# A fourth pair of split buffers for the expert weights, each split one tile further ahead

## The chip, the cores and the metric

The kernel runs on one core of a Trainium2 chip (trn2). The metric is the device time of one execution in microseconds. A core has TensorE (matmuls), VectorE (DVE in the rows), ScalarE (ACT), GpSimd (POOL), SyncE (SP), which here starts the weight loads, and 16 DMA engines.

## The reference, cut to what matters

Two layers over 256 tokens of width 1024. Each has a mixer (retention, a state-space part and stick-breaking attention) and a feed-forward part; the first layer's is dense, the second's has 8 experts of which each token takes 2. All is float32.

```python
def swiglu(h, wg, wu, wd):
    a = jnp.einsum('bsd,df->bsf', h, wg)
    b = jnp.einsum('bsd,df->bsf', h, wu)
    return jnp.einsum('bsf,fd->bsd', jax.nn.silu(a) * b, wd)

def moe_swiglu(h, router_w, wg, wu, wd):
    logits = jnp.einsum('bsd,de->bse', h, router_w).astype(jnp.float32)
    top_val, top_idx = lax.top_k(logits, TOP_K)
    gates = jax.nn.softmax(top_val, axis=-1)
    combine = jnp.sum(jax.nn.one_hot(top_idx, N_EXPERTS, dtype=jnp.float32) * gates[..., None], axis=-2)
    out = jnp.zeros_like(h)
    for e in range(N_EXPERTS):
        out = out + combine[..., e:e + 1].astype(h.dtype) * swiglu(h, wg[e], wu[e], wd[e])
    return out
```

D_FF is 3584, so an expert's weights are 3 x 1024 x 3584 floats, 42 MB, and the eight make 336 of the 414 weight tiles that the kernel loads.

## The kernel before

**Tiles and splits.** Every weight comes as a tile of 128 partitions x 2048 floats (1 MB) into one of six slots of `raw`. TensorE multiplies in the fp32r format, and float32 accuracy is kept by three passes (`passes`, lines 1103 to 1105): hi x hi, lo x hi and hi x lo, with hi the rounded value and lo the rest. So each weight tile is split: ScalarE copies `raw` to `w_hi` (line 396), VectorE subtracts `w_hi` from `raw` and writes `w_lo` (line 687). There are three pairs of `w_hi`/`w_lo` (`SPL = 3`). Tile g goes to slot g % 6 and pair g % 3.

**The chain of semaphores.** SyncE loads tile g when the slot's former tile g - 6 has been split (`lo_ready`). ScalarE splits g when it has landed and when `split_used >= g - 2`, that is, when TensorE has used the tiles up to g - 3, whose pair it takes. VectorE waits for `hi_ready`, TensorE for `lo_ready` of its tile and counts `split_used` up behind the last matmul of a tile.

**The expert stage.** The stage works on items: an item is an expert with up to 128 of its tokens, gathered by matmuls with one-hot matrices (`gather_fill`). An item has 7 chunks of 512 hidden columns and a chunk six tiles: two for gate, two for up, two for down. The code goes by pairs of items (`pair(p, more)`), 84 tiles and 14 passes, in a hardware loop, the last pair behind it. Pass k of a pair does, on TensorE: gate of chunk k (tiles 6k - 2 and 6k - 1), in passes 1 and 8 a scatter (lines 1345, 1346) that adds the former item's result, the four transposes of the former chunk's product (line 1371), up of chunk k (tiles 6k and 6k + 1), and down of the former chunk (tiles 6k + 2 and 6k + 3). Beside it ScalarE does its splits, the evacuation of the transposes to `s2T_hi` (`evac_sT`, line 541), the silu (line 548) and, in passes 1 and 8, `take_y` (`y_hi`, line 536); VectorE does the other halves: `s2T_lo` (line 700), the gate product (`gate_times_up`, line 972), `y_lo` (line 954), the addition to `x` (line 948). In pass 10 it also makes the one-hot matrices of the next pair (`select`, lines 931 and 936), and between passes 13 and 14 the gather of the next pair runs (TensorE line 1327, ScalarE 518, VectorE 941). The order on each engine is the order in which the code is written; an engine's queue is strictly in turn. In pass k the splits 6k - 1, 6k and 6k + 1 stand ahead of `evac_sT(k)` and `silu(k)`, and 6k + 2 to 6k + 4 behind them.

**Memory.** `scr` holds scratch of the mixers and, in the feed-forward stages, `silu_g`, `s_act` and `h2T` (the transposed input of the router). The buffers of the mixers (`qkr`, `xbc`, ..., `xtok`) are given back at line 153 and their memory is taken again by `h_hi`, `h_lo`, `y_hi`, `y_lo`, `sel` and `selT`, which only the expert stage uses.

## Time and profile before

| | |
|---|---|
| runs, us | 1576.01, 1576.54, 1578.43; median 1576.54 |
| the profiled execution's own time, us | 1578.47 |
| its span, first to last instruction, us | 1576.7 |
| mean granted clock of TensorE | 0.984 |
| TensorE: matmuls busy, us | 1538.7 (98%) |
| TensorE: weight loads busy, us | 1264.5 (80%) |
| VectorE busy, us | 1196.2 (76%) |
| ScalarE busy, us | 974.9 (62%) |
| splits on VectorE, line 687 | 414, mean 2270 ns, 934.3 us |
| splits on ScalarE, line 396 | 414, mean 1902 ns, 780.6 us |
| loads of expert weights | 336 of 1024 KB, median 6.2 to 7.3 us to land |

The span is what the trace covers; the time of the execution has 1.8 us more around it. Busy time is the time in which an engine has an instruction drawn, and a matmul's drawn time overlaps the next one's start. PEld is TensorE's loading of stationary operands, which runs beside the matmuls. In the rows `L687` is line 687 of the kernel, `w_lo<-raw,w_hi` is what is written and read, and the bracket at the end is how long the engine had been idle and what ended that.

### The profile page before, as it was taken

The numbers are of one execution on the slowest core, as the hardware profiler recorded it, in microseconds if no ns is written. First come the engines' busy times: TensorE is split into PE (matmuls) and PEld (weight loads), VectorE is DVE, ScalarE is ACT, GpSimd is POOL, SyncE is SP. The second block draws the span as 40 slices with busy tenths as digits, with TensorE's granted clock in tenths as the row PEclk, the third lists the DMA queues.
The fourth block names the chain that finished last, engine by engine and source line by source line (L and its number), as shares of the span: only waits on it lengthen the run. The fifth ranks groups of instructions, "written<-read, shape, count | busy, mean of one in ns | idle before, by whom it ended". The sixth has DMA issues, their size and how long they took to land.

```text
span 1576.7 us, 19513 instructions
## 1 busy us (share of the span) xinstructions
PE 1538.7 (98%) x7486; PEld 1264.5 (80%) x7486; DVE 1196.2 (76%) x877; ACT 974.9 (62%) x740; POOL 11.1 (1%) x26
## 2 busy tenths in 40 slices
PE   6999999999999999999999999999999999999996
PEld 5988788887898768888787888887888888888885
DVE  3767545544476668889888889988889988988896
ACT  3564443333456557776766777766777776777774
POOL 2000000000000000000000000000000000000000
PEclk8999999999999999999999999999999999999998
DMA  9434455554434439999999999998999998999992
GB/s 314 148 122 134 157 201 182 191 186 134 157 112 146 134 126 344 374 370 362 361 321 340 369 369 356 364 357 320 364 363 363 357 370 322 354 370 369 356 373 93
DMA packets 188473, 437.74 MB, mean 278 GB/s; under 512 B 7216, under 2 KB 11360, under 8 KB 188272
## 3 DMA queue, kind: packets, MB, share of 16 engines
q1 hardware_dynamic: 186768, 432.50, 76.7%
q0 software_dynamic: 1056, 2.19, 0.8%
q10 hardware_dynamic: 576, 1.97, 0.4%
q8 instruction: 58, 0.95, 0.2%
q14 instruction: 15, 0.12, 0.0%
HBM read 435.59 MB, written 1.05 MB: 277 GB/s over the span
## 4 chain that ended last, share of the span: by engine, by line
PE 88%; DVE 6%; ACT 3%; issue 2%; DMA 1%; DVEq 0%; ACTq 0%
PE ps L1103 27%; PE ps L1105 26%; PE ps L1104 26%; DVE w_lo L687 3%; PE ps L1371 2%; ACT w_hi L396 1%; PE ps L1327 1%; DMA raw<-in_w_in_dram 1%; PE ps L1345 1%; DVE hm L681 1%; PE ps L1098 1%; PE ps L1215 1%; PE ps L1346 1%; PE ps L1496 0%; PE ps L1146 0%
## 5 line engine op out<-in xcount | busy, mean ns | idle before, releaser
L687 DVE TENSOR_TENSOR w_lo<-raw,w_hi 128x2048 fp32r<-128x2048 f32 (+1 forms) x414 | 934.3, 2270 | 253.2 <-ACT w_hi L396 251.9
L396 ACT ACTIVATE w_hi<-raw 128x2048 fp32r<-128x2048 f32 (+1 forms) x414 | 780.6, 1902 | 326.2 <-PE ps L1105 319.6
L1103 PE MATMUL ps<-w_hi,aT_hi 128*128 128x512 f32 (+2 forms) x1312 | 512.6, 391 | 4.4 <-issue 2.8
L1105 PE MATMUL ps<-w_hi,aT_lo 128*128 128x512 f32 (+2 forms) x1312 | 505.2, 385 | 0.0
L1104 PE MATMUL ps<-w_lo,aT_hi 128*128 128x512 f32 (+2 forms) x1312 | 504.5, 384 | 0.0
L1103 PEld LDWEIGHTS ps<-w_hi,aT_hi 128*128 128x128 f32 x1312 | 247.7, 189 | 57.4 <-issue 5.4
L1105 PEld LDWEIGHTS ps<-w_hi,aT_lo 128*128 128x128 f32 x1312 | 247.4, 189 | 50.1
L1104 PEld LDWEIGHTS ps<-w_lo,aT_hi 128*128 128x128 f32 x1312 | 247.9, 189 | 46.7
L1103 PE MATMUL ps<-w_hi,s2T_hi 128*128 128x512 f32 x560 | 222.4, 397 | 1.6 <-DVE s2T_lo L700 1.6
L1105 PE MATMUL ps<-w_hi,s2T_lo 128*128 128x512 f32 x560 | 218.4, 390 | 0.0
L1104 PE MATMUL ps<-w_lo,s2T_hi 128*128 128x512 f32 x560 | 218.3, 390 | 0.0
L1103 PEld LDWEIGHTS ps<-w_hi,s2T_hi 128*128 128x128 f32 x560 | 105.1, 188 | 36.6 <-issue 14.2
L1105 PEld LDWEIGHTS ps<-w_hi,s2T_lo 128*128 128x128 f32 x560 | 105.1, 188 | 22.4
L1104 PEld LDWEIGHTS ps<-w_lo,s2T_hi 128*128 128x128 f32 x560 | 105.2, 188 | 20.2
L541 ACT ACTIVATE s2T_hi<-ps 128x512 fp32r<-128x512 f32 x56 | 33.6, 600 | 79.1 <-PE ps L1371 79.1
L1103 PE MATMUL ps<-aT_hi,w_hi 128*128 128x256 f32 x224 | 67.6, 302 | 8.9 <-DVE w_lo L687 8.7
L700 DVE TENSOR_TENSOR s2T_lo<-ps,s2T_hi 128x512 fp32r<-128x512 f32 (+1 forms) x63 | 46.9, 745 | 26.5 <-ACT s2T_hi L613 24.5
L1104 PE MATMUL ps<-aT_lo,w_hi 128*128 128x256 f32 x224 | 66.3, 296 | 0.0
L1105 PE MATMUL ps<-aT_hi,w_lo 128*128 128x256 f32 x224 | 66.2, 296 | 0.0
L1103 PEld LDWEIGHTS ps<-aT_hi,w_hi 128*128 128x128 f32 x224 | 46.1, 206 | 10.0 <-issue 9.1
L1104 PEld LDWEIGHTS ps<-aT_lo,w_hi 128*128 128x128 f32 x224 | 46.1, 206 | 0.1
L1105 PEld LDWEIGHTS ps<-aT_hi,w_lo 128*128 128x128 f32 x224 | 46.0, 205 | 0.0
(249 smaller groups left out, 823.6 us busy)
## 6 DMA issues: line engine op xcount, KB each, us to landing
raw<-in_moe_w_gate_dram SPq DMA_DIRECT2D x112, 1024.0 KB, 7.2
raw<-in_moe_w_up_dram SPq DMA_DIRECT2D x112, 1024.0 KB, 7.3
raw<-in_moe_w_down_dram SPq DMA_DIRECT2D x112, 1024.0 KB, 6.2
raw<-in_w_in_dram SPq DMA_DIRECT2D x20, 1024.0 KB, 5.6
raw<-in_ffn_w_gate_dram SPq DMA_DIRECT2D x14, 1024.0 KB, 5.0
raw<-in_ffn_w_up_dram SPq DMA_DIRECT2D x14, 1024.0 KB, 5.1
raw<-in_ffn_w_down_dram SPq DMA_DIRECT2D x14, 1024.0 KB, 4.8
raw<-in_w_out_dram SPq DMA_DIRECT2D x8, 1024.0 KB, 5.0
```

What stands on the lines that cost most here:

```text
L396: nc.scalar.activation(w_hi[:, slot % SPL, 0:n], raw[:, slot, 0:n], ACT.Copy).then_inc(hi_ready, 1)
L541: nc.scalar.activation(s2T_hi[:, 0:4, :].rearrange("p a b -> p (a b)"), ps[:, 2, :], ACT.Copy)\
L681: V.scalar_tensor_tensor(hm[:, b, :], x[:, b, :], sm(1)[:, 2 + b:3 + b], normw, ALU.mult, ALU.mult)\
L687: V.tensor_tensor(w_lo[:, slot % SPL, 0:n], raw[:, slot, 0:n], w_hi[:, slot % SPL, 0:n].bitcast(F32), ALU.subtract).then_inc(lo_ready[slot ...
L700: return V.tensor_tensor(dst.rearrange("p a b -> p (a b)"), src, hi.rearrange("p a b -> p (a b)").bitcast(F32), ALU.subtract)
L1098: mm(ps[:, bank, :], zeros[:], zeros[:, 0:1].to_broadcast([P, 512]), start=True, stop=True, skip_group_check=True)
L1103: mm(out, lhs_hi, rhs_hi, start=start, stop=False, skip_group_check=True)
L1104: mm(out, lhs_hi, rhs_lo, start=False, stop=False, skip_group_check=True)
L1105: return mm(out, lhs_lo, rhs_hi, start=False, stop=stop, skip_group_check=True)
L1215: ins = mm(ps[:, 4 + 2 * g + hh // 2, (hh % 2) * T:(hh % 2) * T + T], cst[0:SH, C_ID + h:C_ID + h + 1].to_broadcast([SH, P]), csT, start=T ...
L1327: ins = mm(ps[:, 5 + fill % 3, (k % 2) * 256:(k % 2) * 256 + 256], part[:, b, k * P:(k + 1) * P], sel[:, b, 1:3, :].rearrange("p e s -> p ...
L1371: ins = nc.tensor.transpose(ps[:, 2, j * P:(j + 1) * P], s_act[:, j * P:(j + 1) * P], ident)
```

## The change

There is a fourth pair, `w4_hi`/`w4_lo`, used in the expert stage alone. Tile number `pos` of a pair of items goes to buffer pair `pos % 4` (`moe_hi`, `moe_lo`); 84 is divisible by four, so this holds over all pairs of items. From the stage's fifth tile on a split waits for `split_used >= g - 3`, that is, for the tiles up to g - 4; the fourth tile (index 3), the first in the new pair, waits for none. In pass k the splits 6k, 6k + 1 and 6k + 2 stand ahead of `evac_sT` and 6k + 3 to 6k + 5 behind it. `scr` moves into the mixers' part of the memory, `h2T` gets a place of its own there that is given back after routing, and `silu_g` and `s_act` become buffers of their own.

```diff
@@ -48,6 +48,7 @@
 EPS = 1e-6
 SC = 384
 RAW, SPL = 6, 3
+MSPL = 4
 SUB = 2048
 MIX_SUBS, ITEM_SUBS = 18, 6 * FC
 MIX_BASE = [0, MIX_SUBS + ITEM_SUBS]
@@ -126,7 +127,6 @@
         s2T_lo = sb("s2T_lo", [P, NB * 4, P], F32R)
         cst = sb("cst", [P, C_ALL])
         bqk = sb("bqk", [P, 4, T])
-        scr = sb("scr", [P, 3, 4 * SC])
         prm_rows = sb("prm_rows", [PRM, LAYERS, P])
         prm = sb("prm", [P, PRM])
         heads8 = sb("heads8", [P, LAYERS, 3, SH])
@@ -142,6 +142,7 @@
         def mix(name, shape):
             return mixing.enter_context(nc.sbuf_tensor(name, shape, F32))
 
+        scr = mix("scr", [P, 3, 4 * SC])
         qkr = mix("qkr", [P, 4 * SC])
         xbc = mix("xbc", [P, XT, T + TAPS - 1])
         cv = mix("cv", [P, XT, T])
@@ -152,6 +153,14 @@
         xtok = mix("xtok", [P, NB, SH * HD])
         mixing.close()
 
+        routing = ExitStack()
+        h2T = routing.enter_context(nc.sbuf_tensor("h2T", [P, 2 * KD, P], F32))
+        routing.close()
+
+        w4_hi = sb("w4_hi", [P, 1, SUB], F32R)
+        w4_lo = sb("w4_lo", [P, 1, SUB], F32R)
+        silu_g = sb("silu_g", [P, 512])[:]
+        s_act = sb("s_act", [P, 512])[:]
         h_hi = sb("h_hi", [P, NB, D], F32R)
         h_lo = sb("h_lo", [P, NB, D], F32R)
         y_hi = sb("y_hi", [P, D], F32R)
@@ -173,9 +182,7 @@
         cvf = cv[:].rearrange("p a b -> p (a b)")
         xbf = xbc[:].rearrange("p a b -> p (a b)")[:, 0:4 * SC]
 
-        silu_g, s_act = flat[:, 0:512], flat[:, 512:1024]
         silu_g2, s_act2 = flat[:, 0:1024], flat[:, 1024:2048]
-        h2T = flat[:, 0:2048].rearrange("p (k t) -> p k t", k=2 * KD)
 
         def sm(i, n=16):
             return small[:, i, 0:n]
@@ -232,6 +239,14 @@
         def at(pos):
             return pos % 6, pos // 6
 
+        def moe_hi(pos):
+            return w_hi[:, pos % MSPL, :] if pos % MSPL < SPL else w4_hi[:, 0, :]
+
+
+        def moe_lo(pos):
+            return w_lo[:, pos % MSPL, :] if pos % MSPL < SPL else w4_lo[:, 0, :]
+
+
         def pair_view(aT, q):
             return aT[:].rearrange("p (e k) s -> p k e s", e=2)[:, 2 * q:2 * q + 2]
 
@@ -522,6 +537,12 @@
                 nc.scalar.activation(selT[:].rearrange("p i b s -> p (i b s)"), ps[:, 7, :], ACT.Copy)\
                     .then_inc(selT_ready, 1)
 
+            def moe_split(g, pos, slot, rnd):
+
+                act.wait_ge(landed[slot], (rnd + 1) * 16)
+                act.wait_ge(split_used, g - (MSPL - 1))
+                nc.scalar.activation(moe_hi(pos), raw[:, slot, :], ACT.Copy).then_inc(hi_ready, 1)
+
             def pair(p, more):
 
                 g0 = MOE_BASE + p * (6 * PAIR)
...
@@ -548,32 +569,33 @@
                     nc.scalar.activation(silu_g, ps[:, 0, :], ACT.Silu).then_inc(silu_done, 1)
 
                 for k in range(1, PAIR):
-                    sp_(6 * k - 1)
                     sp_(6 * k)
                     if k in (1, FC + 1):
                         act.wait_ge(split_used, g0 + 6 * k - 2)
                         take_y()
                     sp_(6 * k + 1)
+                    sp_(6 * k + 2)
                     evac_sT(k)
                     silu(k)
-                    sp_(6 * k + 2)
                     sp_(6 * k + 3)
                     sp_(6 * k + 4)
+                    if more or k < PAIR - 1:
+                        sp_(6 * k + 5)
                 k = PAIR
                 if more:
                     gather_hi(p + 1, 0)
                     gather_hi(p + 1, 1)
                     gather_hi(p + 1, 2)
-                    sp_(6 * k - 1)
+                    sp_(6 * k)
                     gather_hi(p + 1, 3)
                     sel_transposed(p + 1)
-                    sp_(6 * k)
                     sp_(6 * k + 1)
+                    sp_(6 * k + 2)
                     evac_sT(k)
                     silu(k)
-                    sp_(6 * k + 2)
                     sp_(6 * k + 3)
                     sp_(6 * k + 4)
+                    sp_(6 * k + 5)
                 else:
                     sp_(6 * k - 1)
                     sel_transposed(p + 1)
@@ -588,11 +610,13 @@
                     gather_hi(0, q)
                 sel_transposed(0)
                 split(g0 + 2, 2, r0)
-                split(g0 + 3, 3, r0)
+                act.wait_ge(landed[3], (r0 + 1) * 16)
+                nc.scalar.activation(moe_hi(3), raw[:, 3, :], ACT.Copy).then_inc(hi_ready, 1)
                 act.wait_ge(s_ready, FC)
                 act.wait_ge(split_used, g0 + 2)
                 nc.scalar.activation(silu_g, ps[:, 0, :], ACT.Silu).then_inc(silu_done, 1)
-                split(g0 + 4, 4, r0)
+                moe_split(g0 + 4, 4, 4, r0)
+                moe_split(g0 + 5, 5, 5, r0)
                 act.wait_ge(y_zero, 1)
                 with act.Fori(0, last) as p:
                     pair(p, True)
@@ -953,13 +977,19 @@
                 dve.wait_ge(y_hi_ready, n + 1)
                 V.tensor_tensor(y_lo[:], banks(3, 5), y_hi[:].bitcast(F32), ALU.subtract).then_inc(y_lo_ready, 1)
 
+            def moe_split(g, pos):
+
+                dve.wait_ge(hi_ready, g + 1)
+                V.tensor_tensor(moe_lo(pos), raw[:, pos % 6, :], moe_hi(pos).bitcast(F32), ALU.subtract)\
+                    .then_inc(lo_ready[pos % 6], 1)
+
             def pair(p, more):
 
                 g0 = MOE_BASE + p * (6 * PAIR)
                 s0 = FC + p * PAIR
 
                 def lo(pos):
-                    split(g0 + pos, pos % 6)
+                    moe_split(g0 + pos, pos)
 
                 def evac_sT(k):
 
@@ -980,18 +1010,19 @@
                         add_y(2 * p + k // FC, 1, k // FC)
 
                 for k in range(1, PAIR):
-                    lo(6 * k - 1)
                     lo(6 * k)
                     if k in (1, FC + 1):
                         take_y_lo(2 * p + k // FC)
                     lo(6 * k + 1)
+                    lo(6 * k + 2)
                     evac_sT(k)
                     add_block0(k)
-                    lo(6 * k + 2)
                     lo(6 * k + 3)
                     lo(6 * k + 4)
                     gate_times_up(k)
                     add_block1(k)
+                    if more or k < PAIR - 1:
+                        lo(6 * k + 5)
                     if k == FC + 3:
                         dve.wait_ge(x_added, p * 4 + 4)
                         select(p + 1, True, range(3) if more else range(1))
@@ -1000,15 +1031,15 @@
                     gather_lo(p + 1, 0)
                     gather_lo(p + 1, 1)
                     gather_lo(p + 1, 2)
-                    lo(6 * k - 1)
+                    lo(6 * k)
                     gather_lo(p + 1, 3)
-                    lo(6 * k)
                     lo(6 * k + 1)
+                    lo(6 * k + 2)
                     evac_sT(k)
-                    lo(6 * k + 2)
                     lo(6 * k + 3)
                     lo(6 * k + 4)
                     gate_times_up(k)
+                    lo(6 * k + 5)
                 else:
                     lo(6 * k - 1)
                     evac_sT(k)
@@ -1023,8 +1054,9 @@
                 for q in range(4):
                     gather_lo(0, q)
                 split(g0 + 2, 2)
-                split(g0 + 3, 3)
-                split(g0 + 4, 4)
+                moe_split(g0 + 3, 3)
+                moe_split(g0 + 4, 4)
+                moe_split(g0 + 5, 5)
                 dve.wait_ge(silu_done, FC + 1)
                 dve.wait_ge(split_used, g0 + 4)
                 V.tensor_tensor(s_act, ps[:, 1, :], silu_g, ALU.mult).then_inc(s_ready, 1)
@@ -1347,9 +1379,9 @@
                              skip_group_check=True)
                 ins.then_inc(comb_psum, 1)
 
-            def moe_proj(bank, e, slot, rnd, half):
-                pe.wait_ge(lo_ready[slot], rnd)
-                hi, lo = win_view(w_hi, slot % SPL, 512), win_view(w_lo, slot % SPL, 512)
+            def moe_proj(bank, e, pos, rnd, half):
+                pe.wait_ge(lo_ready[pos % 6], rnd)
+                hi, lo = (a.rearrange("p (k n) -> p k n", k=4) for a in (moe_hi(pos), moe_lo(pos)))
                 for kk in range(4):
                     k = 4 * half + kk
                     ins = passes(ps[:, bank, :], aT_hi[:, KD * e + k, :], aT_lo[:, KD * e + k, :], hi[:, kk, :],
...
```

ScalarE at the start of the loop over pairs, before: `L396` is a split's first half, `y_hi` is `take_y`, `s2T_hi` is `evac_sT(1)`; the register and ISA rows prepare a wait.

```order
L395 ISA
L396 ACTIVATE w_hi<-raw 128x2048
L393 ISA
L395 REGISTER_ALU
L396 ACTIVATE w_hi<-raw 128x2048
L536 ACTIVATE y_hi<-ps 128x1024
L395 REGISTER_ALU
L396 ACTIVATE w_hi<-raw 128x2048
L540 REGISTER_ALU
L541 ACTIVATE s2T_hi<-ps 128x512
```

The same place of the changed kernel, where `L544` is a split's first half in the stage:

```order
L543 ISA
L544 ACTIVATE w_hi<-raw 128x2048
L574 REGISTER_ALU
L557 ACTIVATE y_hi<-ps 128x1024
L544 ACTIVATE w4_hi<-raw 128x2048
L543 REGISTER_ALU
L544 ACTIVATE w_hi<-raw 128x2048
L561 REGISTER_ALU
L562 ACTIVATE s2T_hi<-ps 128x512
```

Before, `y_hi` stood behind the splits of tiles 5 and 6; now it stands behind that of tile 6 alone, since tile 5 is split ahead of the loop. The evacuation has three splits ahead of it in both.

VectorE in the second pass, from the last split ahead of `evac_sT` (`s2T_lo`) to behind the gate product (`scr<-ps,scr`, later `s_act<-ps,silu_g`), before:

```order
L687 TENSOR_TENSOR w_lo<-raw,w_hi 128x2048
L700 TENSOR_TENSOR s2T_lo<-ps,s2T_hi 128x512
L686 REGISTER_ALU
L687 TENSOR_TENSOR w_lo<-raw,w_hi 128x2048
L686 REGISTER_ALU
L687 TENSOR_TENSOR w_lo<-raw,w_hi 128x2048
L686 REGISTER_ALU
L687 TENSOR_TENSOR w_lo<-raw,w_hi 128x2048
L970 REGISTER_ALU
L972 TENSOR_TENSOR scr<-ps,scr 128x512
```

The same place of the changed kernel:

```order
L983 TENSOR_TENSOR w_lo<-raw,w_hi 128x2048
L724 TENSOR_TENSOR s2T_lo<-ps,s2T_hi 128x512
L982 REGISTER_ALU
L983 TENSOR_TENSOR w4_lo<-raw,w4_hi 128x2048
L982 REGISTER_ALU
L983 TENSOR_TENSOR w_lo<-raw,w_hi 128x2048
L1000 REGISTER_ALU
L1002 TENSOR_TENSOR s_act<-ps,silu_g 128x512
L982 REGISTER_ALU
L983 TENSOR_TENSOR w_lo<-raw,w_hi 128x2048
```

The split in the first row was that of tile 6k + 1 and is now that of 6k + 2. Of the three splits behind the evacuation one now stands behind the gate product.

## Rows read from the trace of the kernel before

**Rows 1.** Busy time by window: engines, granted clock, DMA share, GB/s.
```profile
580.00:1560.00 980.00, 971.26 (x4386) 790.94 (x4385) 863.66 (x520) 698.83 (x467) 0.00 (x0) 1.00 0.97 351
640.00:700.00 60.00, 60.00 (x271) 48.80 (x270) 52.04 (x29) 44.22 (x30) 0.00 (x0) 1.00 1.02 373
850.00:855.00 5.00, 5.00 (x24) 4.14 (x23) 5.00 (x5) 3.40 (x3) 0.00 (x0) 1.00 1.02 399
```

**Rows 2.** Waits, 580 to 1560 us: us in total, times, longest us.
```profile
PEld ps L1103 <- issue: 17.9, 46, 2.0
...
PEld ps L1103 <- DVE w_lo L687: 3.0, 5, 1.1
PEld ps L1345 <- DVE y_lo L954: 3.0, 6, 0.7
...
PE ps L1327 <- DVE aT_lo L941: 2.7, 3, 0.9
```

**Rows 3.** Timeline of one pass: start us, us, instruction, idle before.
```profile
608.24 0.60 PE L1371 MATMUL ps<-cst,scr 128*128 128x128 f32 x4
...
609.85 3.72 ACT L396 ACTIVATE w_hi<-raw 128x2048 fp32r<-128x2048 f32 x2
...
611.20 0.39 PE L1105 MATMUL ps<-w_hi,aT_lo 128*128 128x512 f32 x1
...
611.80 2.29 DVE L687 TENSOR_TENSOR w_lo<-raw,w_hi 128x2048 fp32r<-128x2048 f32 x1 [1.24 <-ACT w_hi L396]
...
613.91 0.39 PE L1105 MATMUL ps<-w_hi,aT_lo 128*128 128x512 f32 x1
614.21 0.19 PEld L1103 LDWEIGHTS ps<-w_hi,s2T_hi 128*128 128x128 f32 x1 [0.33 <-issue]
614.24 0.47 PE L1103 MATMUL ps<-w_hi,s2T_hi 128*128 128x512 f32 x1
...
614.54 0.40 PE L1104 MATMUL ps<-w_lo,s2T_hi 128*128 128x512 f32 x1
...
625.22 0.60 PE L1371 MATMUL ps<-cst,scr 128*128 128x128 f32 x4
```

**Rows 4.** Timeline: the last stop of this kind.
```profile
1545.98 4.49 DVE L687 TENSOR_TENSOR w_lo<-raw,w_hi 128x2048 fp32r<-128x2048 f32 x2 [1.24 <-ACT w_hi L396]
...
1548.39 0.19 PEld L1103 LDWEIGHTS ps<-w_hi,s2T_hi 128*128 128x128 f32 x1 [0.32 <-issue]
```

**Rows 5.** Timeline of a pass with a scatter ahead of its down tiles.
```profile
714.89 4.49 DVE L687 TENSOR_TENSOR w_lo<-raw,w_hi 128x2048 fp32r<-128x2048 f32 x2 [0.28 <-ACT w_hi L396]
...
717.91 0.40 PE L1346 MATMUL ps<-y_lo,selT 128*128 128x512 f32 x1
...
718.15 0.39 PE L1103 MATMUL ps<-w_hi,s2T_hi 128*128 128x512 f32 x1
```

**Rows 6.** Timeline: y_hi, y_lo and the scatter that reads them.
```profile
706.69 1.00 ACT L536 ACTIVATE y_hi<-ps 128x1024 fp32r<-128x1024 f32 x1
...
709.03 1.22 DVE L954 TENSOR_TENSOR y_lo<-ps,y_hi 128x1024 fp32r<-128x1024 f32 x1
...
709.88 0.39 PE L1105 MATMUL ps<-w_hi,aT_lo 128*128 128x512 f32 x1
710.30 0.50 PE L1345 MATMUL ps<-y_hi,selT 128*128 128x512 f32 x1
```

**Rows 7.** Timeline: TensorE at the split behind the selection.
```profile
760.08 0.39 PE L1105 MATMUL ps<-w_hi,aT_lo 128*128 128x512 f32 x1
...
760.62 0.50 PE L1103 MATMUL ps<-w_hi,aT_hi 128*128 128x512 f32 x1 [0.15 <-DVE w_lo L687]
```

**Rows 8.** Landings of raw, 640 to 800 us; a load and its split.
```profile
DMA to landing us min/median/max: 4.9/6.8/7.8
...
641.24 0.37 SPq L247 DMA_DIRECT2D raw<-in_moe_w_up_dram  x1
...
653.93 1.92 ACT L396 ACTIVATE w_hi<-raw 128x2048 fp32r<-128x2048 f32 x1 [0.80 <-PE ps L1105]
```

More of the change, by code:

```diff
@@ L532, in sp_ @@
                     slot, r = at(pos)
-                    split(g0 + pos, slot, r0 + r)
+                    moe_split(g0 + pos, pos, slot, r0 + r)
                 def take_y():
@@ L1364, in proj @@
                 def proj(bank, e, pos, half):
-                    slot, r = at(pos)
-                    moe_proj(bank, e, slot, r0 + (r + 1), half)
+                    moe_proj(bank, e, pos, r0 + (pos // 6 + 1), half)
                 def transpose_s(k):
@@ L1376, in down @@
                     pe.wait_ge(lo_ready[slot], r0 + (r + 1))
-                    hi = w_hi[:, slot % SPL, :].rearrange("p (k n) -> p k n", k=2)
-                    lo = w_lo[:, slot % SPL, :].rearrange("p (k n) -> p k n", k=2)
+                    hi, lo = (a.rearrange("p (k n) -> p k n", k=2) for a in (moe_hi(pos), moe_lo(pos)))
                     first = (k - 1) % FC == 0 and half == 0
```

## The prediction

> **What bounds the kernel now.** I read the busy times by window first. The expert stage, which the change touches, fills the time from about 566 us to the end. In its 580 to 1560 us TensorE is busy for 971.3 of 980.0 us, VectorE for 863.7, ScalarE for 698.8, and the clock is at its upper level (granted 1.00, that is 2.4 GHz) throughout [rows 1]. So at most 8.7 us of plain idle time stands in this window, and a first guess would be that buffers can gain little. The busy time hides some of it, though: a matmul is drawn with 0.39 us and the next one starts 0.23 us after it, so a pause of a tenth of a microsecond lies under the drawn end of the one before. The Trainium skill's page Trace Analysis, Identifying the Most-Contended Engine, says just this, that matmul busy time is no measure of the room left and that the busy share of the weight loads is a better one; here that is 790.9 of 980 us, 81%. By that share a fifth of the stage would be open to gain. The starts below say otherwise, and the sum goes by them.
>
> The waits of the stage are next [rows 2]. ScalarE waits for TensorE in front of its splits, for a pair of buffers to come free, and no engine waits for a transfer; what counts is TensorE's own waits. TensorE's weight loads wait 46 times with no releaser named, 17.9 us together, 2.0 us the longest; five times for a split by VectorE; six times for y_lo; and its matmuls three times for the gather's aT_lo.
>
> One pass shows what the 46 are [rows 3]. A pass is six tiles of weights, four for gate and up and two for down. The four transposes start at 608.24, and those of the next pass at 625.22, 16.98 us later. ScalarE has to evacuate them and do the silu before it starts the split of the first down tile, at 609.85, although that split's buffer came free with the tile ahead of the transposes. VectorE starts its half at 611.80 and takes 2.29 us, to 614.09. TensorE's ordinary rhythm is 12 starts from 611.20 to 613.91, 0.226 us each. The next weight load should begin with the matmul at 613.91, but comes at 614.21, 0.12 us after VectorE's end. The matmul follows 0.33 us after the one before, and the next one 0.30 us later, since its own weights were late too. One such stop costs (0.33 - 0.226) + (0.30 - 0.226) = 0.18 us. The last one in the trace is alike: VectorE ends at 1545.98 + 2.29 = 1548.27, the weight load comes at 1548.39 [rows 4]. There are 44 of them, these two the first and the last, found by their starts; their 88 gaps sum to 27.5 us, where the rhythm would give 88 x 0.2265 = 19.9: 7.6 us, 0.173 for each stop. The other two of the 46 are no waits for a split: they stand where TensorE branches back in its loop over the pairs, the longest of 2.0 us among them, and stay.
>
> **The change part by part.** *Position of the splits.* Every split from the stage's fourth tile on now waits for the fourth tile before it to be used, not the third, and in both engines' queues stands one tile earlier. So the split of tile g+1 falls where that of tile g was: same releaser, same neighbours. In an ordinary pass ScalarE's split of the first down tile now takes the place of the one that ends before the evacuation. VectorE's end for it moves from 614.09 to where the split before it now ends, some 4 us sooner. The end at 614.09 becomes the next tile's, which is needed a tile (2.7 us) later than the stop. All 44 stops go: 7.6 us.
>
> *y in the two passes that start with a scatter.* y_hi at 706.69 stands behind a split of 1.92 us that starts near 704.8 when the last down tile has been used; now y_hi comes first. y_lo starts at 709.03 and its reader, the matmul of line 1345, comes at 710.30, 0.42 us after the matmul at 709.88 and not 0.23 [rows 6], and its successor is late by another 0.11 (a second gap as in [rows 3]). y_hi would now run from about 704.8 to 705.8. VectorE's split ahead of y_lo starts at 704.8 at the latest, since ScalarE's half of it is done before y_hi, and ends by 707.1; y_lo (1.22 us) ends by 708.3, over 1.5 us ahead of its reader. Six waits are listed [rows 2]; the first and longest of them, 0.7 us at the stage's start, stays, since there y_hi waits for the same splits as before. 5 x (0.19 + 0.11) = 1.5 us.
>
> *The selection.* Once in each of three pairs VectorE does seven small instructions just before a split that TensorE then needs at once: 760.08 to 760.62, 0.54 us, instead of 0.23 [rows 7], 0.31 us and again 0.11 behind it. Now that split's tile is 2.7 us from its use. 3 x 0.42 = 1.3 us.
>
> *Things moved and worth nothing.* gate_times_up, the second addition of y and the selection now stand ahead of the sixth split and not behind it. Before the gate product VectorE has two splits and not three; it starts some 2.3 us sooner, and its wait for TensorE's up tiles is over when the first down tile begins. What is queued behind it is a split with 3 us to spare. The gather's copies stand behind the same number of splits as before, so TensorE's 2.7 us for aT_lo [rows 2] stay. At the stage's start the silu waits for the second tile as before and the fifth tile's split still stands behind it, so the 1.1 us wait there (the longest of the five) stays. The last pass drains as before. scr, silu_g, s_act and h2T only change place.
>
> *Transfers.* The number and size are unchanged. A load still starts when the split six tiles earlier is done, and both move by one tile together, so load and split keep their distance: issue at 641.24, split at 653.93, 12.7 us, against 7.8 us for the slowest landing in 640 to 800 us [rows 8]. That leaves about 5 us. The pass must now move its 6 MB in 16.8 us and not 16.98; the DMA engines have been at 373 GB/s for 60 us and reached 399 in a window of 5 us [rows 1]. The new pace is 373 x 16.98 / 16.8 = 377.
>
> Sum: 7.6 + 1.5 + 1.3 = 10.4 us. The profiled execution took 1578.47 us (span 1576.7, the rest around it), so the same execution would take 1568.1. It was 1.93 us above the median of the runs, 1576.54; I forecast the median, 1576.54 - 10.4 = **1566.1 us**. Bounds of the sum: at least 2.8 us if the 44 gaps are not waits for a split, and at most 10.4 + 2.7 (gather) + 1.9 (start of the stage) = 15 us if every short wait went.
>
> **The rivals.** *A: the 44 gaps belong to the turn from gate and up to down.* Two semaphores (s2T_lo and the split) are asked for there, and the gap might be the price of asking. For it: always the same place. Against: the weight load follows VectorE's end by 0.12 us both at 614.21 [rows 3] and at 1548.39 [rows 4]; and in a pass with a scatter between, the down tile's split ended at 714.89 + 2.29 = 717.18 and the down matmul at 718.15 follows 717.91 by 0.24, with both semaphores asked for [rows 5]. Then only 2.8 us come: 1573.7, 0.18% less, which passes for no change. Chance 6%.
>
> *B: the transfers are at their limit and take the gain.* For it: the DMA engines' share is 0.97 of the stage and 1.02 of a window of passes [rows 1]. Against: nobody waits for a landing, and windows at 399 GB/s exist. Even were 373 the ceiling, each pass would eat 0.18 us of a reserve of 5 us, and the gathers refill it. If it did bind from the start, the pace would be today's: 1576. Chance 4%. The Trainium skill's page DMA: Bandwidth & Descriptors, Where 436 GB/s comes from, gives about 358 GB/s as the HBM side's limit for one core, and about 425 as measured with the pair's other core idle. By the first this stage would be bound by transfers already and nothing could be gained; the trace's 373 over 60 us stands above it, so the measurement decides for the second.
>
> *C: slower, since the fourth pair is dearer to split than the other three.* One tile in four, 84 of 336, goes to another region. The trace shows no price for it; splits into the pairs that there are take 2.29 us [rows 3]. VectorE is free for 980.0 - 863.7 = 116 us of the window [rows 1], 1.4 us for each of the 84, so it decides from a split of about 3.7 us on; at twice 2.29 us it would add 84 x 2.29 - 116 = 76 us: about 1642. Chance 2%. Below that point it costs nothing.
>
> *D: more than the sum.* TensorE comes earlier and the short waits of the gather and the stage's start shrink with the new order: up to 1562. Chance 6%.
>
> **How the numbers follow.** Forecast 82%, its own range 1564.5 to 1569 (the three runs lay from 0.5 below to 1.9 above their median, and 0.3 us each way for the sum). The range for 8 in 10 takes in the near part of D and part of the way to A: 1563.5 to 1570. A measurement can tell some 0.2% (3.2 us) from no change. Faster by more than that: forecast and D, 88%, less 1% for a partial A. Within it: A and B and that 1%, 11%, of which I give 1% to slower by an unforeseen small wait. Slower: 3%. So 0.87, 0.10, 0.03.
>
> **What would show it.** The pass between transposes falls from 16.98 to 16.80 us. TensorE's weight loads keep 2 waits without a releaser and not 46, and of the five for a split only the first. y_lo's line keeps one wait. aT_lo keeps three, 2.7 us. The splits' mean stays at 2.29 and 1.92 us with w4 in their name. ScalarE still waits for TensorE, not for a landing. I am wrong if the 0.33 us gap stands in front of down though the split ended 4 us before (A), if ScalarE's releaser becomes a DMA (B), or if VectorE's splits of w4_lo are longer than 2.3 us (C).

## The result, and the profile after

The changed kernel took 1573.27 us (median of 20 runs, 1570.50 to 1578.31), the kernel before 1577.12 us beside it (20 runs, 1574.77 to 1580.54): a ratio of 0.9976, 95% interval 0.9969 to 0.9983, so 3.9 us less. The forecast was 1566.1, range 1563.5 to 1570.0. The side is right, and the time is missed by 7 us. The profiled execution took 1573.65 us (span 1571.9).

The waits first, in the stage from 575 to 1556 us (total, times, longest, in us). They answer to [rows 2]:

```profile
PEld ps L1135 <- issue: 3.7, 2, 1.9
...
PE ps L1359 <- DVE aT_lo L965: 2.1, 3, 0.7
...
PEld ps L1135 <- DVE w_lo L983: 1.1, 1, 1.1
PEld ps L1377 <- DVE y_lo L978: 0.8, 1, 0.8
```

The waits that were to go are gone: the 46 without a named releaser became 2, the five for a split one, the six for y_lo one. The splits cost what they did (busy us, mean ns; waits behind them):

```profile
L983 DVE TENSOR_TENSOR w_lo<-raw,w_hi 128x2048 fp32r<-128x2048 f32 x333 | 754.1, 2288 | 111.9 <-ACT w_hi L544 111.0
L544 ACT ACTIVATE w_hi<-raw 128x2048 fp32r<-128x2048 f32 x332 | 630.3, 1920 | 171.7 <-PE ps L1137 171.7
```

(A `w4_hi` is shown as `w_hi`, since numbers are left out of names.) So where did the time go? One pass tells it, the timeline that answers to [rows 3] (start us, us, instruction):

```profile
606.04 0.60 PE L1402 MATMUL ps<-cst,s_act 128*128 128x128 f32 x4
...
611.73 0.39 PE L1137 MATMUL ps<-w_hi,aT_lo 128*128 128x512 f32 x1
...
611.95 0.39 PE L1135 MATMUL ps<-w_hi,s2T_hi 128*128 128x512 f32 x1
...
614.67 0.40 PE L1135 MATMUL ps<-w_hi,s2T_hi 128*128 128x512 f32 x1
...
617.48 0.40 PE L1135 MATMUL ps<-w_hi,aT_hi 128*128 128x512 f32 x1
...
620.23 0.39 PE L1135 MATMUL ps<-w_hi,aT_hi 128*128 128x512 f32 x1
...
622.96 0.60 PE L1402 MATMUL ps<-cst,s_act 128*128 128x128 f32 x4
```

The stop in front of the down tile is gone: 611.95 follows 611.73 by 0.22. But the pass takes 16.92 us and not 16.80. The first down tile (12 matmuls) takes 614.67 - 611.95 = 2.72 us. The next takes 617.48 - 614.67 = 2.81, the one behind it 620.23 - 617.48 = 2.75. The tile of 2.81 is the one that lies in the fourth pair. No wait is listed in it: each start is simply a little later. Read over the stage by position (median start to start), it is always so: a tile in the fourth pair runs at 0.2337 us and the first seven starts of the tile behind it at 0.232. Everything else runs at 0.2267, but for the first starts behind the transposes, which are late in the kernel before as well. Over all ordinary gaps of the stage the mean rose from 0.2274 to 0.2294 us; in the dense stage, which does not use that pair, it stayed at 0.2269. Passes alternate between 16.92 us (one such tile) and 16.99 (two, the second just ahead of the transposes). Against the forecast's 2 x 16.80 that is 0.31 us in two passes, and as an estimate 8.7 us for the 28 pairs of passes that the stage's 336 tiles make (a run below measures 7.8).

Summed over the last 54 passes of the stage: before 945.9 us, after 942.5. The rest of this document asks what makes a pair of buffers slow to read, and what the change would be worth without it.

### The profile page after: what moved, and what is told of

Same layout as the page of the kernel before. It is cut to its first block, busy times and chain, and to the rows that moved or that the text cites. A ratio compares the mean times of both kernels' runs of the same rounds, so it can differ in the third digit from the quotient of the medians.

```text
span 1571.9 us, 19519 instructions
## 1 busy us (share of the span) xinstructions
PE 1537.6 (98%) x7486; PEld 1269.9 (81%) x7486; DVE 1189.3 (76%) x877; ACT 974.8 (62%) x740; POOL 11.1 (1%) x26
## 4 chain that ended last, share of the span: by engine, by line
PE 89%; DVE 5%; ACT 3%; issue 2%; DMA 1%; DVEq 0%; ACTq 0%
PE ps L1135 28%; PE ps L1137 27%; PE ps L1136 27%; PE ps L1402 2%; DVE w_lo L711 1%; DVE w_lo L983 1%; PE ps L1130 1%; PE ps L1359 1%; DMA raw<-in_w_in_dram 1%; DVE hm L705 1%; PE ps L1377 1%; ACT w_hi L411 1%; PE ps L1378 1%; PE ps L1247 0%; ACT w_hi L544 0%
## 5 line engine op out<-in xcount | busy, mean ns | idle before, releaser
L983 DVE TENSOR_TENSOR w_lo<-raw,w_hi 128x2048 fp32r<-128x2048 f32 x333 | 754.1, 2288 | 111.9 <-ACT w_hi L544 111.0
L544 ACT ACTIVATE w_hi<-raw 128x2048 fp32r<-128x2048 f32 x332 | 630.3, 1920 | 171.7 <-PE ps L1137 171.7
L711 DVE TENSOR_TENSOR w_lo<-raw,w_hi 128x2048 fp32r<-128x2048 f32 (+2 forms) x81 | 176.9, 2187 | 136.5 <-ACT w_hi L411 136.4
L411 ACT ACTIVATE w_hi<-raw 128x2048 fp32r<-128x2048 f32 (+2 forms) x81 | 147.8, 1830 | 137.2 <-PE ps L1137 131.0
```

Of the source, the lines that this page charges most:

```text
L411: nc.scalar.activation(w_hi[:, slot % SPL, 0:n], raw[:, slot, 0:n], ACT.Copy).then_inc(hi_ready, 1)
L544: nc.scalar.activation(moe_hi(pos), raw[:, slot, :], ACT.Copy).then_inc(hi_ready, 1)
L711: V.tensor_tensor(w_lo[:, slot % SPL, 0:n], raw[:, slot, 0:n], w_hi[:, slot % SPL, 0:n].bitcast(F32), ALU.subtract).then_inc(lo_ready[slot ...
L983: V.tensor_tensor(moe_lo(pos), raw[:, pos % 6, :], moe_hi(pos).bitcast(F32), ALU.subtract)\
```

## Experiments

Times are medians, ratios are against the kernel before on the same chip, with their 95% interval. "Pass" is the time between two transposes without a gather or scatter in it.

### 1. Is it the place? Four layouts

The kernel before, its third pair put where the fourth lies (tile `pos` to `w4` when `pos % 3 == 2`, layout of the changed kernel):

```diff
+            return w_hi[:, pos % 3, :] if pos % 3 < 2 else w4_hi[:, 0, :]
```

> The kernel before (three pairs, its order, its gate), with the third pair of the expert stage put where the fourth pair of the changed kernel lies (177568 and 185760 bytes into each partition) and the small buffers laid out as in the changed kernel. Place theory (TensorE's rhythm is slower while the moving operand lies there: in the changed kernel the 12 matmuls of such a tile start 0.2337 us apart and the first seven of the tile behind it 0.232, against 0.227): every third tile, about 112 of them, at some 0.08 + 0.04 us, so 13 us slower than before, about 1590 us, with slow tiles only in buffer 2. Theory that the rhythm fell because TensorE no longer stops, or because four pairs are split (contention, dispatch): no change, 1577 us, all tiles at 0.227.

Measured: 1582.20 us, 1.0057 (1.0039 to 1.0076). Slow tiles in buffer 2 alone, pass 17.14 us. So the price exists without a fourth pair. It is 7.4 us and not 13. A likely reason, not tested alone, is that part of it lies beside the stops that remain.

The changed kernel with its parts in another order in memory, first with the fourth pair low and the stationary operands high:

```diff
         w_lo = sb("w_lo", [P, SPL, SUB], F32R)
+        (the mixers' scratch, w4_hi, w4_lo and what follows them)
         x = sb("x", [P, NB, D])
```

> The changed kernel with nothing but addresses changed: the mixers' scratch and what lies over it, the fourth pair among it, right behind the low halves (fourth pair at 114816 and 123008), and x, hm, the stationary operands and the tables behind that (aT_hi from 182496). Place theory: all tiles at 0.227 us, and the 10.4 us that the waits were worth arrive: about 1567 us. No-stops theory: as the changed kernel, 1573 us, mean start to start 0.2294 us in the stage.

Measured: 1597.69 us, 1.0161 (1.0130 to 1.0192), the opposite of what I expected. Every tile of the expert and of the dense stage was slow, mean 0.2342 us, pass 17.30, though the old three pairs had not moved. My place theory in its first form was wrong: here it was the stationary operands that had moved.

> The changed kernel with nothing but addresses changed: the four stationary buffers of the stage (aT, s2T) lowest, at 16512 to 41088, then both sets of halves, then the landing slots (90240 to 139392); the fourth pair stays at 177568. If the place of the moving operand decides alone: fourth-pair tiles still at 0.2337, 1573 us. If it is moving and stationary operand in one part of the memory: all tiles at 0.227, about 1567 us. No-stops theory: 1573 us with the same tiles slow.

Measured: 1572.23 us, 0.9987 (0.9974 to 1.0001), tiles in the fourth pair slow as before (0.2337), so the two need not be in one part of memory.

> The changed kernel with nothing but addresses changed: stationary operands at 82048 to 106624, high halves of the three old pairs at 106624 to 131200, low halves at 131200 to 155776, fourth pair at 177568. Reads the rhythm at three heights in one trace. If all above about 128 KiB is slow: the pass that reads the low halves (a third of the matmuls) at 0.234 in every tile, about 7 us more than the changed kernel, 1580 us. If only the upper part (above some 160 KiB) is slow: as the changed kernel, 1573 us. No-stops theory: 1573 us.

Measured: 1573.58 us in one run, the same pattern; low halves at 131200 to 155776 read at 0.2267.

### 2. Height or alignment? Padding

All of this still fitted two readings: operands above some 160 KiB are slow, or operands that begin 32 bytes off a multiple of 64 are.

```diff
+        pad = sb("pad", [P, 8])          # 24 in the second
         mixing = ExitStack()
```

> The changed kernel with 32 bytes of padding ahead of the mixers' scratch, so that the fourth pair begins at 177600 and 185792 (multiples of 64) where it began 32 bytes past a multiple of 64. Alignment theory (a matmul whose moving or stationary operand begins 32 bytes off a multiple of 64 starts some 0.007 us later; the runs so far fit it, the slow stationary operands at 182496 too): all tiles at 0.2267, the stage's mean start to start down from 0.2294, some 3990 matmuls by 0.0026, so 10.4 us less than the changed kernel, about 1563 us. Height theory (every operand above a line between 155776 and 177568 is slow, either one): nothing changes, 1573 us. If only multiples of 128 count: 1573 us here and 1563 us with 96 bytes.

> The changed kernel with 96 bytes of padding at the same place: the fourth pair begins at 177664 and 185856, multiples of 128. Alignment at 64 or at 128: about 1563 us, all tiles at 0.2267. Height: 1573 us.

> The kernel of the run fourth_pair_low (1597.7 us, every matmul of the expert and dense stages at 0.234) with x, hm and the stationary operands moved up by 32 bytes more, to 182528 and on, multiples of 64. Alignment theory: all tiles at 0.2267 in both stages, about 1563 us, 34 us less. Height theory: still 1597 us, all tiles at 0.234.

> The kernel before (three pairs, multiples of 64 already) with 32 bytes of padding ahead of scr, so that the operands of the transposes, the gather, the scatter and the mixers in scr and behind it begin at multiples of 64 where they were 32 past. Alignment theory: the seven slow starts behind each pass's transposes go, the stage's mean 0.2274 to 0.2268 over some 3900 matmuls, 2.5 us, and a little in the mixers: about 1574 us, and the padded changed kernel 10.4 us below it (the forecast's three waits, now without the price of the place). Height theory: no change from the kernel before, 1576 us.

Measured: after_pad32 1570.99 us, 0.9970 (0.9957 to 0.9983); after_pad96 1568.89, 0.9964 (0.9944 to 0.9983); all_high_aligned 1589.18, 1.0085 (1.0062 to 1.0109); before_pad32 1575.05, 0.9998 (0.9980 to 1.0016). Both readings failed. Alignment at 64 or 128 did not bring 0.2267, but 32 bytes changed the rhythm, which height alone would not: the fourth pair's tiles began with starts of up to 0.236 and went to a pattern of 0.231, 0.226, 0.229 (mean of the tile 0.2304), and with 96 bytes to 0.237, 0.229 in turn.

> None of the network is computed; the output is x. One and the same matmul (128 x 512 float32r, as in the expert stage) runs alone, no other engine at work: 24 in a row with the moving operand in each of 49 blocks of 4 KiB (block i at 24704 + 4096 i bytes of a partition, the stationary one fixed at 106624), then 24 in a row with the stationary operand in each block (moving fixed at 65664). Height theory: 0.2267 us from start to start up to a line between 155776 and 177568, about 0.233 above, as moving and as stationary. If the place only matters beside the writes of other engines (contention): 0.2267 everywhere. If it is the distance of the two operands that counts: slow blocks in both sweeps at other places, symmetric around the fixed one.

Measured: 0.2267 us once a block had settled, in each of the 49 blocks between 24704 and 225408, as moving and as stationary operand. That rules height out. But I had stepped by 4096 bytes, and every block began at the same remainder.

> The changed kernel with only addresses changed: everything that TensorE reads (both sets of halves, the four stationary buffers, tables, the fourth pair at 104640 and 112832, activations, h, y, selections) below 155936, x, hm, the landing slots (from 172320) and small tables above. Height theory: all tiles at 0.2267, the settling behind the transposes gone as well, 57 passes: 3990 matmuls by 0.0026 us = 10.4 us less than the changed kernel, 1563 us. If the slots above cost the splits or the transfers something, less than that. Contention theory: between 1565 and 1573 us.

> The kernel before laid out in the same manner (three pairs, everything that TensorE reads below 155936). Height theory: 0.2274 to 0.2267 over 3900 matmuls, 2.7 us less than before, about 1574 us, so that changed_all_low stays 10 to 11 us below it, which is the forecast's sum. Contention theory: as before, 1577 us.

Measured: 1570.04 us, 0.9966 (0.9948 to 0.9983), and 1573.69, 0.9998 (0.9982 to 1.0014). These are changed_all_low and before_all_low. The first had, gap by gap, the pattern of after_pad32. One has its fourth pair at 104640, the other at 177600 bytes. What these share is the remainder by 256: 192. In all fast kernels both operands stood at 128; in the changed kernel the fourth pair stands at 160 (177568 = 693 x 256 + 160), 32 off the stationary ones (131200 = 512 x 256 + 128).

### 3. The offset within 256 bytes

The pass pattern alone, 36 matmuls for each offset, in one run:

```diff
+            for i in range(36): mm(ps[:, 0, :], S(i, 0), M(i, 32), start=i == 0, stop=i == 35, **opts)
```

> None of the network is computed; the output is x. The pass pattern of the expert stage (high by high, low by high, high by low, 128 x 512 float32r) runs alone, 36 matmuls in a row, once for each offset: the moving operand moved by 0 to 512 bytes, then the stationary, then both by the same, then both by different amounts; at offset 0 both begin 128 bytes past a multiple of 256, as in the kernel before. Offset theory (the rhythm depends on where operands begin within 256 bytes; so far 128 past is fast and 160, 192, 0 for the moving and 224, 0 for the stationary operand are slow, and two kernels with the fourth pair at 177600 and at 104640, both 192 past, show the same gaps to the nanosecond): 0.2267 at offsets 0, 256 and 512, 0.230 to 0.234 between, in both sweeps; in the sweep with both moved alike 0.2267 throughout if only their difference counts, slow if each must begin at 128 past. Contention with other engines: 0.2267 everywhere.

Beside TensorE nothing runs (window, busy time of TensorE's matmuls and weight loads, VectorE, ScalarE, GpSimd, granted clock, DMA share, GB/s):

```profile
150.00:524.00 374.00, 371.98 (x1633) 295.42 (x1631) 0.00 (x0) 0.00 (x0) 0.00 (x0) 1.00 0.00 1
```

Three blocks of its timeline: moving operand 32 bytes further (line 170), 256 bytes further (line 198), both 32 bytes further (line 254). A short matmul on `z` ends each block:

```profile
31.44 8.63 PE L170 MATMUL ps<-mv,st 128*128 128x512 f32 x36
39.92 0.23 PE L171 MATMUL ps<-z 128*128 128x128 bf16 x1
```

```profile
150.61 8.45 PE L198 MATMUL ps<-mv,st 128*128 128x512 f32 x36
158.90 0.23 PE L199 MATMUL ps<-z 128*128 128x128 bf16 x1
```

```profile
387.30 8.44 PE L254 MATMUL ps<-mv,st 128*128 128x512 f32 x36
395.58 0.23 PE L255 MATMUL ps<-z 128*128 128x128 bf16 x1
```

From its first start to that short matmul, a block takes 8.48 us with the moving operand alone moved by 32 bytes, 8.29 with it moved by 256, and 8.28 with both moved by 32. It is TensorE's own reading of its two operands, and their difference counts. The mean of the last 24 gaps of each block stands beside what the kernels showed. There it is the mean over whole tiles, the first, slower starts included, hence 0.2304 beside 0.2289:

| moving minus stationary, modulo 256 | alone | in a kernel |
|---|---|---|
| 0 | 0.2267 | 0.2267, all old pairs |
| 32 | 0.2333 | 0.2337, fourth pair of the changed kernel; 0.2332, before_pairs_plus32 |
| 64 | 0.2289 | 0.2304, after_pad32 and changed_all_low |
| 128 | 0.2321 | 0.2324, after_pad96 and all_high_aligned |
| 160 | 0.2345 | 0.2342, fourth_pair_low |
| 240 (moving moved) | 0.2367 | none |

Moving the stationary operand by 256 - d gave within 0.0006 us what moving the other by d gave, for d in steps of 32 (224 and 32: 0.2333 each; 192 and 64: 0.2289 each; 96 and 160: 0.2344 and 0.2345; 128 and 128: 0.2327 and 0.2321). With both moved alike, eight offsets, always 0.2267; with both moved differently, seven of eight gave their difference's value within the same 0.0006, and one (moving 64, stationary 192) 0.2333 for 0.2321. At odd multiples of 16 the difference alone does not do: the moving operand 16 bytes further gave 0.2317, the stationary one 16 bytes back 0.2267.

The Trainium skill says on its page TensorE: Matmul & The Clock Gate, Step-by-step: what each phase is for, that TensorE has two read ports, so that loading the next weights takes nothing from the running matmul. The table does not bear out that the two loads never touch: with nothing else at work, the two operands' addresses alone change the rhythm by up to 4%. The measurement decides; by what mechanism they meet, and whether bandwidth has to do with it, no run here tells.

> The changed kernel with 224 bytes of padding ahead of the mixers' scratch, so that the fourth pair begins at 177792 and 185984, 128 bytes past a multiple of 256 like the other three pairs and the stationary operands. Offset theory: the fourth pair's tiles at 0.2267 like the others, no settling behind them; stage's mean 0.2274 or below, 57 passes of 16.80 us (the forecast's figure), some 8 to 10 us less than the changed kernel, 1564 us. If a period of 512 or more counts (256 only coincided): 1570 to 1573 us.

Measured: **1564.62 us, 0.9926 (0.9911 to 0.9942)**, 12 us below before. The same pass as above; its fourth-pair tile now takes 611.77 - 609.05 = 2.72 us, and the pass is 617.22 - 600.40 = 16.82 with rounding (mean of 37 ordinary passes 16.80):

```profile
600.40 0.60 PE L1403 MATMUL ps<-cst,s_act 128*128 128x128 f32 x4
...
609.05 0.39 PE L1136 MATMUL ps<-w_hi,s2T_hi 128*128 128x512 f32 x1
...
611.77 0.39 PE L1136 MATMUL ps<-w_hi,aT_hi 128*128 128x512 f32 x1
...
617.22 0.60 PE L1403 MATMUL ps<-cst,s_act 128*128 128x128 f32 x4
```

The 54 passes sum to 934.7 us: 7.8 below the changed kernel, 11.2 below before.

> The kernel before with both sets of halves 32 bytes further (65696 and 90272) and everything behind them 256 bytes further, so that only the moving operands' offset within 256 bytes changes, from 128 to 160. Offset theory: every tile of the expert and dense stages at 0.2337 as the fourth pair's in the changed kernel: 3900 matmuls by 0.0063 and 2000 of the dense stage by 0.0068, some 30 to 38 us slower, about 1610 us. Otherwise: 1575 us.

Measured: 1599.36 us, 1.0146 (1.0132 to 1.0161). All tiles of both stages at 0.2332 (a tile of twelve from 640.22 to 643.02 is 2.80 us):

```profile
640.22 0.40 PE L1105 MATMUL ps<-w_hi,s2T_hi 128*128 128x512 f32 x1
...
643.02 0.40 PE L1105 MATMUL ps<-w_hi,aT_hi 128*128 128x512 f32 x1
```

So 32 bytes on two tensors cost this tuned kernel 22.6 us. It is less than my 30 to 38, which counted 2000 matmuls for the dense stage, where its 42 tiles have 1008, and forgot that a slower TensorE meets shorter stops (pass 17.27, where 72 gaps of 0.0064 on 16.98 would give 17.44).

> Control: the kernel before with 224 bytes of padding ahead of scr, so that scr, s_act and the buffers behind it stand at the offsets they have in after_pad224; its three pairs are in the good offset in both. If after_pad224 owes its gain to the waits that went: 1575 to 1577 us, at most 2 us less than before. If it owes it to other operands that moved into the good offset: 1570 us or less.

Measured: 1576.53 us, 1.0007 (0.9993 to 1.0020). The padding alone gives the old kernel nothing, so the gain of after_pad224 does not come from the other buffers that the padding moves.

### 4. Order or fourth pair: which half ends the stops?

after_pad224 with the order of before:

```diff
                 for k in range(1, PAIR):
+                    sp_(6 * k - 1)
                     sp_(6 * k)
                     sp_(6 * k + 1)
-                    sp_(6 * k + 2)
                     evac_sT(k)
                     silu(k)
+                    sp_(6 * k + 2)
```

> after_pad224 (fourth pair in the good offset, gate of the fourth tile before) with the order of ScalarE's and VectorE's work put back to that of the kernel before: the split of the first down tile again behind the evacuation and the silu. Theory that the order brings the gain: silu asks for the tile ahead of the transposes anyway, so this split again starts 1.6 us behind the transposes and its low half ends too late: the 44 stops stay, pass 16.97 us, about 1575 us. Theory that the later gate brings it: pass 16.80 us, about 1565 us.

Measured: 1573.81 us, 0.9984 (0.9969 to 0.9999). The stops are all there, 46 unnamed waits as in [rows 2], pass 16.96 to 17.00:

```profile
PEld ps L1132 <- issue: 17.3, 46, 2.0
```

The later gate alone took only the waits for y_lo (54 passes sum to 943.4 us, 2.5 below before).

> after_pad224 with MSPL = 3: the changed kernel's order on three pairs, each split asking for the third tile before it to be used, as in the kernel before; no tile goes through the fourth pair. By the rows of one pass: the split of the first down tile starts right at the transposes (608.24 there), its low half ends near 612.5, s2T_lo near 613.1, and TensorE wants both from 613.9 on; the next split starts near 611.4, not later than the 611.77 of before. Order theory: the 44 stops go without a fourth pair, pass 16.80 us, about 1566 us. Gate theory (the fourth pair is needed): stops stay, moved to s2T_lo, 16.97 us or more, 1575 us or above.

```diff
-MSPL = 4
+MSPL = 3
```

Measured: 1584.98 us, 1.0063 (1.0047 to 1.0079), slower, and yet the order theory was right: ordinary passes 16.80 us with three pairs. The loss is in the three passes with a gather, 28.3, 29.0 and 29.1 us where before has 22.3. The timeline of the first:

```profile
802.96 0.39 PE L1137 MATMUL ps<-w_hi,s2T_lo 128*128 128x512 f32 x1
...
803.38 1.91 ACT L545 ACTIVATE w_hi<-raw 128x2048 fp32r<-128x2048 f32 x1 [2.26 <-PE ps L1137]
805.20 1.07 ACT L534 ACTIVATE aT_hi<-ps 128x512 fp32r<-128x512 f32 x2
...
805.83 0.74 PE L1359 MATMUL ps<-sel,h_lo 128*128 128x256 f32 x4 [2.49 <-ACT aT_hi L534]
```

The gather's copy aT_hi stands behind a split that waits for the down tile to be used (802.96 + its end), and TensorE's next gather matmuls wait for the copy. Behind two such waits the clock was lower too (window, PE busy, ..., granted clock, DMA share, GB/s):

```profile
809.00:812.00 3.00, 3.00 (x13) 2.66 (x12) 0.69 (x1) 0.60 (x1) 0.00 (x0) 0.63 0.89 308
```

and matmuls started 0.427 us apart there, the 1.2 GHz level, for some 2 us, where they start 0.227 apart at 2.4 GHz. In the other two gather passes it lasted longer: the granted clock was 0.50 over 1058 to 1061 us and 0.53 over 1061 to 1064, and 0.50 over 1310 to 1316. With a fourth pair that split does not have to wait for this tile, and the gather passes stay at 22.3. So that is what the fourth pair is for in this change. It can be had more cheaply:

```diff
(kernel before, three pairs, the new order, but in the pass ahead of a gather)
+                    if k < PAIR - 1:
+                        sp_(6 * k + 5)
...
                     gather_hi(p + 1, 2)
                     sp_(6 * k - 1)
                     gather_hi(p + 1, 3)
```

> The kernel before, its memory and its three pairs, with the changed kernel's order in every pass (split of the first down tile ahead of the evacuation and the silu), except that the last split of the pass ahead of a gather stays where it was, behind three of the gather's copies. In new_order_three_pairs the ordinary passes fell to 16.80 us and only the three gather passes grew, by 6.0, 6.8 and 6.8 us, since the gather's copies queued behind a split that waited for a down tile. If that is the whole of its 10 us loss: ordinary passes 16.80, gather passes about 22.3 as before, the stops (7.6 us) and the selection (1.3) gone and the y_lo waits left: 8.9 us less than before, about 1567 us. If three pairs have a second price that the gather hid: ordinary passes above 16.90 or gather passes above 24, 1572 us or more.

Measured: **1563.84 us, 0.9918 (0.9900 to 0.9935)**, with no fourth pair and no further memory. Ordinary passes 16.79, gather passes 22.30, 22.28 and 22.30. A pass of it:

```profile
623.01 0.60 PE L1377 MATMUL ps<-cst,scr 128*128 128x128 f32 x4
...
623.20 1.92 ACT L396 ACTIVATE w_hi<-raw 128x2048 fp32r<-128x2048 f32 x1 [0.81 <-PE ps L1111]
...
625.16 2.29 DVE L690 TENSOR_TENSOR w_lo<-raw,w_hi 128x2048 fp32r<-128x2048 f32 x1 [0.43 <-ACT w_hi L396]
...
627.37 0.68 DVE L703 TENSOR_TENSOR s2T_lo<-ps,s2T_hi 128x512 fp32r<-128x512 f32 x1
...
628.69 0.19 PEld L1109 LDWEIGHTS ps<-w_hi,s2T_hi 128*128 128x128 f32 x1
```

The split of the first down tile starts 0.19 us behind the transposes, its low half is done at 627.45, s2T_lo at 628.05, and TensorE comes at 628.69, 0.64 us later. It came out 3 us below my expectation. The passes behind two of the gathers shrank, from 19.75 and 19.45 to 18.61 and 18.66 us, which I had not foreseen and did not test alone. Most of that lies where TensorE branches back in its loop: from the last start before to the first behind it took 1.95 and 1.65 us in the kernel before, 1.00 and 1.04 here, and 1.92 and 1.99 in after_pad224. Why it differs between kernels stays open, with one trace of each. Between this kernel and after_pad224 the intervals overlap: which is faster is not settled.

## Why the prediction was right and wrong

- *The 44 stops, 7.6 us.* Right in cost and place. They were waits for VectorE's split and went with the order: the weight loads' unnamed waits fell from 46 to 2, and with the slow rhythm taken away the pass is the 16.80 us of the forecast.
- *y_lo, 1.5 us, and the selection, 1.3 us.* The waits went as said: one y_lo wait is left in 575 to 1556 us, one for a split. A last wait for y_lo of 2.8 us stands behind that, in the drain at the kernel's end.
- *Transfers, the gather, the stage's start.* Right: three waits for aT_lo, 2.1 us where there were 2.7; the first wait for a split is still 1.1; ScalarE still waits for TensorE; 374 GB/s in 640 to 700 us, for 373 in [rows 1].
- *"scr, silu_g, s_act and h2T only change place", things moved and worth nothing, and no line at all for the place from which TensorE reads one tile in four.* This is the step that failed. I took 0.2265 us as the rhythm of a matmul wherever its operand lies. Rival C did ask what the new place costs, but only for the splits that write it (2.29 us, and so they stayed), not for the 12 matmuls that read it. The missing term was estimated above at 8.7 us, and the 54 passes measure it, after against after_pad224, as 942.5 - 934.7 = 7.8. That leaves 10.4 - 7.8 = 2.6 us of the forecast's gain, where 3.9 came (3.4 in the 54 passes).
- *The sum.* With the term removed, after_pad224 came to 12.2 us by medians (11.2 in the 54 passes) for the forecast's 10.4, at 1564.6 us for 1566.1. The interval of the medians, 9 to 14 us, holds the forecast's sum. The 0.8 us that the passes show over it is also what is missing in the line above; it is spread over small pieces, such as the gather passes (22.18 us for 22.29 before), and was not separated.
- *Rivals.* A's time, 1573.7, was nearly the measured one, but its reason was false: no gap is left at the turn to down. B is out (374 GB/s and no wait for a landing). C's mechanism, a slower split, did not occur. The result, 3.9 us, lies a little above the sum's lower bound of 2.8; I gave that end 6%, because I tied it to one story about the stops.
- *The change as described.* Of its two halves the order ends the stops and the fourth pair only shields the gather from it. Both could be had with three pairs.

## What to carry to other kernels

The stream of 128 x 512 float32r matmuls measured here is sensitive to the difference of its moving and its stationary operand's addresses modulo 256 bytes; other types and sizes were not measured. Keep the difference at zero (pad new buffers to the remainder of the old ones), and after any change of layout compare the start-to-start time of ordinary matmuls, tile by tile, with the old one. The loss shows in no list of waits. When a buffer is to be added to end a wait, try first whether the order of the waiting engine's queue alone ends it, and look at what then stands behind the moved instruction in the rarest pass, not only in the common one. And when a layout effect is measured alone, step by amounts that are not multiples of the period one may be looking for.

## What was not expected of the hardware

- The same 128 x 512 float32r matmul starts every 0.2267 us or every 0.2289 to 0.2367 us by the difference of the two operands' addresses modulo 256 bytes, on an otherwise idle core. The slow rhythms are regular patterns (0.232, 0.226, 0.229; or 0.231, 0.235, 0.233, 0.234).
- After a break (transposes, a short matmul, a slow tile) the first starts are late by about 0.01 us or less before the steady 0.2267 is back, in the good offset as well: in map_of_places two starts (0.232, 0.231), in after_pad224 five behind the transposes (0.231 to 0.236 and less), in after_pad32 nine. Together that is some 0.01 to 0.04 us each time.
- Behind two waits of TensorE of 2.5 and 1.7 us in a row (new_order_three_pairs) its clock stood at the 1.2 GHz level for about 2 us (granted clock 0.63 over 809 to 812 us, matmuls 0.427 us apart). In the kernel before, with a longest gap of 1.2 us in the same place, it stayed at 1.00.
